# A decoder block on eight cores: stage order of the norms, layer-norm statistics and mixer-output tiles

**Trace summary.** One profiled execution on the slowest core, in us unless ns is written; L12 is line 12 of the kernel. 1 busy time (PEld: TensorE's weight loads), 2 busy tenths in 40 slices (PEclk: granted clock), 3 DMA queues, 4 the chain that ended last, 5 costly groups with the idle time before them and its releaser, 6 DMA issues.

```text
span 2201.3 us, 28286 instructions; the slowest of 8 cores (2178.1 to 2201.3 us)
## 1 busy us (share of the span) xinstructions
PE 1630.0 (74%) x9832; PEld 839.5 (38%) x9832; DVE 674.4 (31%) x1271; ACT 695.2 (32%) x1488; POOL 116.7 (5%) x211
## 2 busy tenths in 40 slices
PE   2322698697986849998888216998755989989896
PEld 1222356454564514433333003443332444434343
DVE  1221155445554542211010552333440131212211
ACT  4455234545444442212122541111230311313110
POOL 0000100000000000000000000000010101011110
PEclk9999999899998959998989558999877999999898
DMA  3221311111111012100000014110729639194570
GB/s 98 78 76 56 72 25 26 34 40 25 25 26 25 1 20 39 20 1 0 1 0 1 0 19 68 20 25 20 177 69 159 108 86 153 40 154 77 111 128 39
DMA packets 29515, 117.85 MB, mean 54 GB/s; under 512 B 3520, under 2 KB 3648, under 8 KB 28480
## 3 DMA queue, kind: packets, MB, share of 16 engines
q0 software_dynamic: 17712, 74.98, 20.2%
q1 hardware_dynamic: 11664, 41.06, 5.9%
HBM read 182.61 MB, written 8.39 MB: 87 GB/s over the span
## 4 chain that ended last, share of the span: by engine, by line
PE 69%; ACT 11%; DVE 8%; DMA 6%; issue 5%; POOL 2%; DVEq 0%; ACTq 0%; POOLq 0%; SPq 0%
PE ps L244 56%; PE ps L605 6%; PE ps L424 4%; DMA wf<-w_f 3%; PE ps L709 2%; DVE acc L230 2%; ACT junkp L219 2%; ACT xsp L219 2%; DVE t L230 2%; ACT diag L219 1%; PE ps L641 1%; POOL stat L230 1%; DMA wgt<-w_gate 1%; DMA wmo<-w_mo 1%; ACT rb L219 1%
## 5 line engine op out<-in xcount | busy, mean ns | idle before, releaser
L244 PE MATMUL ps<-h2T,wf 128*128 128x512 bf16 x1408 | 315.7, 388 | 59.0 <-DMA wf<-w_f 56.5
L244 PE MATMUL ps<-uT,diag 128*128 128x512 bf16 x992 | 229.9, 395 | 42.5 <-ACT diag L219 37.1
L244 PEld LDWEIGHTS ps<-h2T,wf 128*128 128x128 bf16 x1408 | 140.0, 100 | 233.8 <-issue 75.1
L424 PE MATMUL ps<-ident,xsp 128*128 128x128 f32 x384 | 82.3, 386 | 182.4 <-ACT xsp L219 182.4
L244 PE MATMUL ps<-hT_own,wq 128*128 128x512 bf16 x768 | 188.5, 398 | 19.4 <-DMA wq<-w_qkv 17.9
L233 DVE SCALAR_TENSOR_TENSOR tmp<-ps,bias 128x256 f32<-128x256 f32 (+3 forms) x296 | 135.3, 498 | 98.2 <-PE ps L641 69.6
L244 PEld LDWEIGHTS ps<-uT,diag 128*128 128x128 bf16 x992 | 99.0, 100 | 173.4 <-issue 65.2
L244 PE MATMUL ps<-wf,aT 128*128 128x512 bf16 x704 | 154.1, 379 | 3.9 <-DVE stat L226 2.9
L244 PE MATMUL ps<-hT_own,wgt 128*128 128x512 bf16 x512 | 117.2, 383 | 47.2 <-DMA wgt<-w_gate 47.2
L230 DVE TENSOR_TENSOR aT<-sgf,ps 128x512 bf16<-128x512 f32 x88 | 60.5, 687 | 299.2 <-PE ps L244 283.1
L219 ACT ACTIVATE P<-tmp 128x128 bf16<-128x128 f32 (+2 forms) x296 | 116.7, 409 | 106.1 <-DVE tmp L233 105.4
(11 more groups left out here) (88 smaller groups left out, 1649.7 us busy)
## 6 DMA issues: line engine op xcount, KB each, us to landing
wf<-w_f POOLq DMA_DIRECT2D x88, 512.0 KB, 6.6
wq<-w_qkv POOLq DMA_DIRECT2D x12, 768.0 KB, 8.1
xin<-x_halo SPq DMA_DIRECT2D x16, 512.0 KB, 4.0
xin<-x_own SPq DMA_DIRECT2D x16, 512.0 KB, 4.0
x5in<-x_own SPq DMA_DIRECT2D x16, 512.0 KB, 3.7
y<-x SPq DMA_DIRECT2D x16, 512.0 KB, 2.6
bias<-bias SPq DMA_DIRECT2D x12, 512.0 KB, 4.8
wglu<-w_glu POOLq DMA_DIRECT2D x8, 512.0 KB, 5.0
```

The costliest lines, as they stand in the source:

```text
L244: ins = e.matmul(out, l, r, start=(start and i == 0), stop=(stop and i == n - 1))
L424: ins = e.transpose(self.bank[pb[half]][:, q * 128:(q + 1) * 128], xs[i][:, kc * 128:(kc + 1) * 128], self.ident[:, :])
```

**Old kernel.**

| what | value |
|---|---|
| time, median of 3 | 2202.3 us (2202.04 to 2202.34) |
| profiled execution | 2202.84 us, span of its slowest core 2201.3 us |
| busy in the span | PE 1630.0 us, ACT 695.2, DVE 674.4, POOL 116.7 |
| 0 to 220 us (phase 1) | PE busy 60.1 us, ACT 106.3, DVE 41.7; granted clock 1.00; 66 to 88 GB/s |
| 1250 to 1300 us (layer norm) | PE busy 12.75 of 50 us, DVE 26.92, ACT 26.33; granted clock 0.57 |
| 1560 to 1620 us (mixer output) | PE busy 53.81 of 60 us, DVE 41.10, ACT 19.90; granted clock 0.98; 152 GB/s |
| 1620 to 2201 us (first norm for the FFN, FFN) | PE busy 486.47 of 581 us; granted clock 0.91 |
| layer norm, one tile to the next | 27.6 us (the step L854 begins at 1236.61 and 1264.21) |

**Computes.**

```
h = rms_norm(x, g_pre_mix);  z = h @ w_in          # q, k, v, glu_in, z_ga, z_gc
y_attn = dilated_attention_mixer(q, k, v, ...)
u = u * sigmoid(gate);  u = causal_depthwise_conv(u) + b_dw
mu = mean(u);  xc = u - mu
u = silu(xc * rsqrt(mean(xc * xc) + LN_EPS) * g_ln + b_ln)
y_conv = u @ w_conv_out + b_conv_out
merged = sigmoid(z_ga) * y_attn + sigmoid(z_gc) * y_conv
x = x + rms_norm(merged @ w_mix_out, g_post_mix)
h = rms_norm(x, g_pre_ffn)
x = x + rms_norm(swiglu_ffn(h, w_ffn_in, w_ffn_out), g_post_ffn)
```

**Patch.** Three loops are reordered. In `norm_transpose` the statistics are called two tiles ahead and the scaling one tile ahead of the transposition; in phase 1 all copies out of PSUM go to DVE (before, half to ACT). In the layer norm the sums of the next tile are called before the present tile is finished, on another four banks, and the reciprocal root is made on ACT as Exp of minus half of Ln instead of Sqrt on ACT, a reciprocal and a copy on DVE. In phase 5 the matrix product and statistics of the next tile are called before the present one is finished. The record `b_rs` stays one for all tiles.

```diff
@@ -206,6 +206,7 @@
     def __init__(self, debug=False):
         self.debug = debug
         self.stop = int(os.environ.get("KSTOP", "99"))
+        self.evac_dve_only = False
         self.nc = bass.Bass("TRN2", target_bir_lowering=False)
 
     def act(self, out, in_, func, reads=(), writes=(), pwrites=(), bias=None, scale=None, accum=None):
@@ -428,7 +429,7 @@
             for kc in range(KC):
                 srcp = self.bank[pb[kc // 4]][:, (kc % 4) * 128:(kc % 4 + 1) * 128]
                 for (dst, dbuf) in dst_fn(t, kc):
-                    if kc < 4:
+                    if kc < 4 or self.evac_dve_only:
                         self.ts("dve", dst, srcp, self.vecT[:, kc, gcol:gcol + 1], None, ALU.mult,
                                 reads=[self.bb[pb[kc // 4]], self.b_vec], pwrites=[dbuf])
                     else:
@@ -440,10 +441,14 @@
     def norm_transpose(self, scr, src_fn, n_tiles, dst_fn, gcol, col0):
         stats, scale, transpose = self.norm_stages(scr, src_fn, dst_fn, gcol, col0)
         stats(0)
+        if n_tiles > 1:
+            stats(1)
+        scale(0)
         for t in range(n_tiles):
+            if t + 2 < n_tiles:
+                stats(t + 2)
             if t + 1 < n_tiles:
-                stats(t + 1)
-            scale(t)
+                scale(t + 1)
             transpose(t)
 
     def sq_accum(self, junk, ap, reads, b_ss, ss_ap):
@@ -483,7 +488,9 @@
                 return out
             return [(self.hT_own[:, kc, 128 + (t - 16) * 128:128 + (t - 15) * 128], self.b_hown)]
 
-        self.norm_transpose(scr, src, int(os.environ.get("KTILES", "32")), dst, 0, 0)
+        self.evac_dve_only = True
+        self.norm_transpose(scr, src, 32, dst, 0, 0)
+        self.evac_dve_only = False
 
     def phase2(self):
         S = self.S
@@ -834,15 +841,24 @@
                         reads=[b_dg[s], b_uT[c]], writes=[self.bb[pk]])
                 self.act(sT[:, c, tt * 512:(tt + 1) * 512], self.bank[pk][:, :], AF.Identity,
                          reads=[self.bb[pk], self.b_vec], writes=[b_sT[c][tt]], bias=self.vecT[:, c, 3:4])
-        k_sq = 0
-        k_t = 0
-        for tt in range(4):
+        lnv = [A.alloc("lnv%d" % i, [128, 512], F32) for i in range(2)]
+        m2b = [m2, A.alloc("m2b", [128, 512], F32)]
+        vepsb = [veps, A.alloc("vepsb", [128, 512], F32)]
+        rstdb = [rstd, A.alloc("rstdb", [128, 512], F32)]
+        b_m2s = [Buf() for _ in range(2)]
+        b_ves = [Buf() for _ in range(2)]
+        b_lnv = [Buf() for _ in range(2)]
+        b_rstds = [Buf() for _ in range(2)]
+        cnt = {"sq": 0, "t": 0}
+
+        def ln_a(tt):
+            k = tt % 2
             cs = slice(tt * 512, (tt + 1) * 512)
-            pm, pe2, prs, pnm = 4, 5, 6, 7
+            pm, pe2 = 4 * k, 4 * k + 1
             S.renew(self.bb[pm]), S.renew(self.bb[pe2])
             for c in range(KC):
-                i = k_sq % 2
-                k_sq += 1
+                i = cnt["sq"] % 2
+                cnt["sq"] += 1
                 self.act(sq[i][:, :], sT[:, c, cs], AF.Square, reads=[b_sT[c][tt]], writes=[b_sq[i]])
                 self.mm(self.bank[pm][:, :], [(self.onesm[:, :], sT[:, c, cs])],
                         reads=[self.b_const, b_sT[c][tt]], pwrites=[self.bb[pm]],
@@ -850,23 +866,39 @@
                 self.mm(self.bank[pe2][:, :], [(self.onesm[:, :], sq[i][:, :])],
                         reads=[self.b_const, b_sq[i]], pwrites=[self.bb[pe2]],
                         start=(c == 0), stop=(c == KC - 1))
-            self.act(m2[:, :], self.bank[pm][:, :], AF.Square, reads=[self.bb[pm]], writes=[b_m2])
-            self.stt(veps[:, :], self.bank[pe2][:, :], LN_EPS, m2[:, :], ALU.add, ALU.subtract,
-                     reads=[self.bb[pe2], b_m2], writes=[b_ve])
-            self.act(veps[:, :], veps[:, :], AF.Sqrt, writes=[b_ve])
-            self.S.op("dve", lambda e: e.reciprocal(out=rstd[:, :], in_=veps[:, :]), reads=[b_ve], writes=[b_rstd])
-            self.copy("dve", self.bank[prs][:, :], rstd[:, :], reads=[b_rstd], writes=[self.bb[prs]])
-            self.stt(self.bank[pnm][:, :], self.bank[pm][:, :], -1.0, rstd[:, :], ALU.mult, ALU.mult,
-                     reads=[self.bb[pm], b_rstd], writes=[self.bb[pnm]])
+
+        def ln_b(tt):
+            k = tt % 2
+            pm, pe2, prs, pnm = 4 * k, 4 * k + 1, 4 * k + 2, 4 * k + 3
+            self.act(m2b[k][:, :], self.bank[pm][:, :], AF.Square, reads=[self.bb[pm]], writes=[b_m2s[k]])
+            self.stt(vepsb[k][:, :], self.bank[pe2][:, :], LN_EPS, m2b[k][:, :], ALU.add, ALU.subtract,
+                     reads=[self.bb[pe2], b_m2s[k]], writes=[b_ves[k]])
+            self.act(lnv[k][:, :], vepsb[k][:, :], AF.Ln, reads=[b_ves[k]], writes=[b_lnv[k]])
+            self.act(rstdb[k][:, :], lnv[k][:, :], AF.Exp, reads=[b_lnv[k]], writes=[b_rstds[k]], scale=-0.5)
+            self.act(self.bank[prs][:, :], lnv[k][:, :], AF.Exp, reads=[b_lnv[k]], writes=[self.bb[prs]], scale=-0.5)
+            self.stt(self.bank[pnm][:, :], self.bank[pm][:, :], -1.0, rstdb[k][:, :], ALU.mult, ALU.mult,
+                     reads=[self.bb[pm], b_rstds[k]], writes=[self.bb[pnm]])
+
+        def ln_c(tt):
+            k = tt % 2
+            cs = slice(tt * 512, (tt + 1) * 512)
+            prs, pnm = 4 * k + 2, 4 * k + 3
             for c in range(KC):
-                i = k_t % 2
-                k_t += 1
+                i = cnt["t"] % 2
+                cnt["t"] += 1
                 self.tt("dve", t1[i][:, :], sT[:, c, cs], self.bank[prs][:, :], ALU.mult,
                         reads=[b_sT[c][tt], self.bb[prs]], writes=[b_t1[i]])
                 self.tt("dve", t2[i][:, :], t1[i][:, :], self.bank[pnm][:, :], ALU.add,
                         reads=[b_t1[i], self.bb[pnm]], writes=[b_t2[i]])
                 self.act(sT[:, c, cs], t2[i][:, :], AF.Silu, reads=[b_t2[i], self.b_vec], writes=[b_sT[c][tt]],
                          scale=self.vecT[:, c, 4:5], bias=self.vecT[:, c, 5:6])
+
+        ln_a(0)
+        for tt in range(4):
+            if tt + 1 < 4:
+                ln_a(tt + 1)
+            ln_b(tt)
+            ln_c(tt)
 
     def phase4(self):
         S = self.S
@@ -939,7 +971,7 @@
         junk = ([A.alloc("junk5_%d" % i, [128, D], BF16) for i in range(2)], [Buf() for _ in range(2)], [0])
         b_ss, b_ms, b_rs = Buf(), Buf(), Buf()
         ss, ms, rs = self.stat[:, 0, :], self.stat[:, 1, :], self.stat[:, 2, :]
-        for t in range(16):
+        def front(t):
             i = t % 2
             pp = t % 4
             pa, pb_ = 2 * pp, 2 * pp + 1
@@ -955,10 +987,23 @@
             self.ts("dve", ms[:, cl], ss[:, cl], 1.0 / D, RMS_EPS, ALU.mult, ALU.add, reads=[b_ss], pwrites=[b_ms])
             self.tt("pool", rs[:, cl], ms[:, cl], self.nhalf[:, 0:1], ALU.pow,
                     reads=[b_ms, self.b_const], pwrites=[b_rs])
+
+        def back(t):
+            i = t % 2
+            pp = t % 4
+            pa, pb_ = 2 * pp, 2 * pp + 1
+            cl = slice(32 + t, 33 + t)
+            yps = self.pst[pp][:, :]
             self.stt(t1[i][:, :], yps, rs[:, cl], gbc[:, :], ALU.mult, ALU.mult,
                      reads=[self.bb[pa], self.bb[pb_], b_rs, b_gbc], writes=[b_t1[i]])
             self.tt("dve", x1[:, t, :], t1[i][:, :], xin[i][:, :], ALU.add,
                     reads=[b_t1[i], b_xin[i]], writes=[b_x1[t]])
+
+        front(0)
+        for t in range(16):
+            if t + 1 < 16:
+                front(t + 1)
+            back(t)
         S.renew(self.b_h2T[0])
         self.norm_transpose(self.scr6, lambda i: (x1[:, i, :], b_x1[i]), 4,
                             lambda i, kc: [(self.h2T[0][:, kc, i * 128:(i + 1) * 128], self.b_h2T[0])], 7, 0)
```

**Outcome.** The edit saved 5.7% of the run time.

The ratio to the kernel before is 0.9429, 95% interval 0.9416 to 0.9442; it compares undisturbed executions alone, in which the kernel before took 2202 to 2204.5 us and the changed one 2074.9 to 2079.4 us. The profiled execution took 2078.56 us, its slowest core, core 2, 2077.0 us.

What follows compares the result with a forecast made beforehand. Waits between engines, no engine being full, were taken to set the pace where the change acts. Phase 1 96, layer norm 13 and four-tile norm 6 sum to 115 us off, less a little for clock: 2090 us, 8 in 10 between 2075 and 2120.

Steps and rivals of the forecast that it cites:

- Phase 1 carries the gain: Phase 1: copies and the wait for PE leave ACT; 6.72 us a tile becomes 3.5 to 4.0, 96 us off.
- The 1.10 us wait for the row scale stays: Phase 1, ACT: scaling of tile t+1 still waits for the statistics of t+2 through the shared record, 1.10 us.
- The tile's length: Phase 1: 3.41 us from squares to end of scaling, about 3.5 with issue, 3.5 to 4.0 allowing for loads.
- Layer norm: Layer norm: Ln and two Exps replace reciprocal, copy and Sqrt, no table load added; some 3.3 us a tile, 13 in all.
- The order of tiles: Layer norm: squares still ordered behind the Silus on ACT, so little overlaps; no gain counted.
- Mixer output and the norm behind it: Mixer output: 0 to 2 us off, scaling still waiting for newer statistics; four-tile norm after it: about 6 us off.
- the prediction's opening sentence: Wherever the change acts: no engine is full, and waits between engines set the pace.
- its own 90% for PE: Mixer output loop, at 3.54 us a tile: PE is 90% busy, so only 0 to 2 us to gain.
- the rival: Later stages: clock falls from 0.91 to 0.83, matrix work grows about 120 us, 2210 us; chance of slower 0.02.
- The forecast's own 3 us for a lower clock: Whole kernel: a little taken back from the 115 us gain for a lower granted clock in the denser program.

**Why the prediction was right.**

The forecast was 2090 us, 2075 to 2120. The measured ratio 0.9429 puts the changed kernel at about 2077 us (0.9429 x 2203): inside the range, at its fast end. The main cause is phase 1, which became 102.9 us shorter on core 2, of 120.5 in all, and by the mechanism that the prediction named: the loop closes on ACT, and the change takes work and a wait off ACT. The steps, one by one:

- **Phase 1 carries the gain: right, and a little under-sized.** The prediction took 96 us off it, at 3.5 to 4.0 us a tile. It ran at 3.34 us a tile. Both parts of the edit carry this, and their shares nearly add up. With neither a tile took 6.68 us on average; with the reordering alone 4.25 us and the kernel 2106.7 us; with the moved copies alone 5.66 us and 2150.4 us; with both 3.33 us and about 2077 us. The order takes away ACT's wait of 2.29 us for the transposition, because the scaling of the next tile is already in the queue ahead of the copies; the copies take 1.14 us off ACT's own work. With the old order the moved copies also delay the small statistics step on DVE (0.14 us, the mean from the sum of squares), which stands behind all eight of them: the wait for the transposition goes, but ACT waits 3.52 us for the row scale instead.
- **The 1.10 us wait for the row scale stays: right, and shown.** It stayed, at 1.15 us. The scaling of a tile waits for the scale of the tile after it, since one record stands for all. The trace put PE's name on that wait. With one record for each tile the wait went, phase 1 ran at 2.43 us a tile and the kernel at 2042.0 us.
- **The tile's length: the allowances were not needed.** The prediction read 3.41 us off the rows before, added 0.1 us for issue, and up to 0.5 us in case loads could not keep up. Nothing had to be added: the squares of the next tile begin 0.1 us before the scaling ends (95.63, against 94.58 + 1.15), the changed kernel's first slices show 156 and 153 GB/s, and ACT never waits for an input from 20 to 120 us.
- **Layer norm: right mechanism, 13 us forecast, 16.7 us measured** with the loads behind it. With the old root put back into the new order the kernel took 2090.7 us, so the root is worth some 13 to 14 us, as forecast. The order of tiles, forecast at nothing, gave 3.2 us. Part of that can be seen: the squared mean on ACT no longer waits for the last sum, since the next tile's squares stand between them. The squares do still wait behind the Silus, as the prediction said.
- **Mixer output and the norm behind it: the sum was near, one term was missed.** The forecast was 0 to 2 us off the loop and 6 off the norm; the two together lost 4.6 us. From the first scaling of that norm to the FFN core 2 took 23.5 us before and 15.2 after, 8.3 us less. But from the loop's first product to that scaling it took 64.7 us before and 68.4 after, 3.7 us more. Of that, 2.4 us lie behind the loop's last weight load (8.4 us before, 10.8 after): the finish of a tile is called after the statistics of the next and waits for that tile's scale, so that after the last statistics DVE has two tiles of 2.6 us to finish. The prediction saw that the wait stays, and not that it leaves one tile more for the end. The record of the row scales that all tiles share is the cause: with one for each tile it was 8.2 us again. The other 1.3 us lie in the loop itself, whose length differs as much between the cores of one kernel (56.1 to 57.5 us before), so that they are not shown to be the change's. In the loop PE waits 0.2 us in all, before and after: the prediction's opening sentence, that no engine is full where the change acts, does not hold there, and its own 90% for PE said so.
- **The clock: the rival did not come, and the allowance was not needed.** The rival had the later stages fall from a granted clock of 0.91 to 0.83. In the FFN that of core 2 is 0.93 in both kernels and the stage took 553.7 and 554.7 us. The forecast's own 3 us for a lower clock do not show either: the three stages without an edit (attention to convolution, merge, FFN) took 1729.5 us before and 1726.8 after as a mean of the eight cores. So the 13 us by which the kernel beat the forecast are mostly the 7 us more in phase 1 and the 4 us more in the layer norm.

**What to carry to other kernels.**

Where no engine is full, add up what the in-order engine that closes the loop does and waits for in one tile: the sum is the pace, and calling a stage one tile ahead removes just the waits that then lie behind other work. Before pipelining, look at what a reader really waits for: one record for many tiles makes it wait for the newest, which kept 0.9 us a tile in phase 1 and lengthened the end of the mixer loop by 2.4 us. And moving work to an idle engine can put it ahead of small steps in that engine's queue, on which another engine waits: here the moved copies alone took 1.0 us off a tile, and 2.3 us more came off when the small steps were called before them.

**What the runs showed of the hardware that had not been expected.**

- The releaser that the trace names for a wait can be the wrong one: in the changed kernel 25 of ACT's waits before a scaling bore PE's name (29.1 us in all from 20 to 120 us), and with nothing but the record of POOL's result split, one of 1.4 us was left from 20 to 90 us.
- With a record for each tile the loads of phase 1 ran at 215 GB/s from 20 to 80 us, and ACT waited for an input eleven times in phase 1, 7.7 us in all; at 153 GB/s in the changed kernel, from 20 to 110 us, it never did. DVE was busy for 55.7 of the same 60 us, so that loads are not shown to be what sets the pace there.
- A table load on ACT took 1.28 us, and the next instruction began 0.02 us behind it (1136.23 + 1.28 to 1137.53). "ScalarE: Activation LUTs" of the Trainium skill, section "What ACT_TABLE_LOAD costs", has the same 1283 ns but a total of about 2.66 us for a switch; here the measurement decides: from the end of the instruction ahead of the load, 1135.37, to the next one there are 2.16 us in all, 0.87 of them a wait that ended with DVE's result. The load itself added 1.3 us.
